# Buffers that outlive their stage, loads asked for a stage ahead, and row spreads set among the products of the first tile

## The chip, the cores and the metric

The kernel runs on one core of a Trainium2 chip. A core has five engines that run side by side and meet only at semaphores: TensorE (PE, matmuls and transposes into PSUM), VectorE (DVE), ScalarE (ACT), GpSimd (POOL) and SyncE (SP). SP here only issues transfers and waits; 16 DMA engines carry them out. The metric is the device time of one launch in microseconds (us); lower is better. The median before is 1430.51 us over 3 runs (1430.42 to 1431.55).

## The reference

One layer (DEPTH is 1), float32 throughout, for a prompt of 1024 new frames and a "sample" of 32 frames that continue a running stream with 2048 cached positions. D is 1024.

```
mod = silu(c) @ w_ada + b_ada                    # shift, scale, gate rows, one set for the prompt, one for the sample
h   = rmsnorm(x) * (1 + scale) + shift
u   = h @ w_in                                   # stick-breaking q, k, v; latent q; latent kv; rotary key
o_sb  = stick_breaking_attention(q_sb, k_sb, v_sb)       # 8 heads of 64, strictly causal
o_mla = softmax_attention(q_mla, k_mla, v_mla)           # 8 heads, key 96 wide, causal by chunks of 64
x   = x + gate_a * (concat(o_sb, o_mla) @ w_out)
h2  = rmsnorm(x) * (1 + scale_m) + shift_m
x   = x + gate_m * moe(h2)      # top-1 of 4 groups, then top-2 of its 8 experts, 32 gated MLPs of width 256
```

For the sample the keys and values are the 2048 cached ones followed by the 32 new ones. Outputs are the new x of both streams and the new keys, values and latents.

## The kernel before, in words

The program is a chain of stages, each a function with one block in which every engine has its own written list of instructions. At the end of a block all engines meet at a barrier, so no instruction of a stage starts before the last one of the stage ahead, but a transfer that was issued may land later. Nothing schedules the work: the order is the order of the code, and waits on semaphores do the rest. Stages, in order:

- **A and B** (phase_a, phase_b): modulation rows, then the projections of nine row tiles (eight of the prompt, 128 rows each, and the sample). They store the transposed queries and keys in DRAM (qs_dram, ks_dram, qm_dram), and leave on chip the latent keys kT_m, the values (v_sb, v_m) and w_kvb.
- **C** (phase_cd, L732): the sample's attention over the cache. Its first half is a loop over 16 tiles of cached rows, its second half runs the softmax and stick-breaking weights through products (L1017 to L1026 on PE). The results are gathered in c_o [32, 1024]. At its end SP waits for all of c_o, stores it to o_dram (L853) and waits until the store has landed (L854).
- **E** (phase_e, L1220): the prompt's attention, 32 units (8 row tiles t, 4 head pairs p). A unit's stick-breaking part is: scores by PE (L1342), tanh by ACT, `left` by POOL (L1306), a scan by DVE (L1495), transposes by PE (L1376) and a product (L1396). Its softmax part runs beside it. PE starts unit n's scores ahead of unit n-1's transposes and products. Each tile needs its keys and queries on chip (L1283 to L1285, two buffers in turn), and POOL, ahead of the first `left`, turns the values into differences of neighbours (L1297), for which it waits for all nine transfers of vprev (the values shifted by one row):

```python
            pool.wait_ge(prev_in, 16 * (PT + 1))
            differences(0); differences(1)
            for n in range(NU): left(n); scale(n); ...
```

- **Between E and F** all semaphores made so far are cleared by POOL and a second barrier of all engines follows (retire_semaphores, L119).
- **F** (phase_fr, L1526): for nine tiles (prompt tile 0, the sample, prompt tiles 1 to 7) the product with w_out (`project`, 16 matmuls of 512 columns per tile, each counted twice in the profile), residual, norm, routing, and the lists of rows for each expert. PE, DVE and ACT pipeline it: while PE multiplies tile n, DVE and ACT finish tile n-1. Ahead of the tiles, eight rows of 1024 numbers (shift, scale, gate of both streams) are spread over all 128 partitions: PE turns one (`spread`, 8 transposes, L1662), DVE or ACT copies it out of PSUM (L1822, L1766), through three PSUM areas C[0], C[1], B in turn. w_out and the sample's rows o are loaded when F starts (L1612, L1614).
- **G** (phase_g, L1978): 26 blocks of experts, weights streamed through six slots. Slots 0 and 1 are filled during F, the other transfers start with G. Each expert's weights are three transfers of 1 MB. For each block SP loads the list of its rows (L2094), POOL gathers the rows and scatters the results.

The listing below gives the functions that the change touches, with the line numbers of the profile.

## Time and profile before

| | us |
|---|---|
| median of 3 runs | 1430.51 |
| the profiled execution | 1429.0 |
| its span in the profile | 1427.4 |
| first transfer of E issued at | 589.70 |
| first instruction of F at | 885.39 |
| first transfer of G issued at | 1070.98 |

Busy over the span: PE 1244.9 us (87%), DVE 708.4 (50%), ACT 379.3 (27%), POOL 210.6 (15%). PE's busy time holds stages with different limits, and pipelined matmuls count as busy from start to modelled end; what a change in one stage can move is read from the waits in that stage. All times below are from the start of the profiled span; the 1.6 us between span and execution time lie outside it.

### The profile page before, as it was taken

How to read it: one execution, taken by the hardware profiler on the slowest of the kernel's cores; microseconds unless marked ns; L12 is line 12 of the kernel's file. 1: busy time of each engine (PE TensorE's matmuls, PEld its weight loads, DVE VectorE, ACT ScalarE, POOL GpSimd, SP SyncE). 2: the span in 40 equal slices, each digit the busy share in tenths (PEclk: the TensorE clock that was granted, in tenths of full speed). 3: DMA queues.
4: the chain of work that ended last, by engine and by line, in shares of the span. 5: the costliest groups of instructions: out<-in, count | busy, mean ns of one | idle time of the engine just before them, and what ended most of it. 6: DMA issues, size and time to landing. Idle time of an engine off the chain costs nothing. (4 is left out here: it accounts for less than half of the span.)

```text
span 1427.4 us, 18529 instructions
## 1 busy us (share of the span) xinstructions
PE 1244.9 (87%) x6710; PEld 713.5 (50%) x6711; DVE 708.4 (50%) x1379; ACT 379.3 (27%) x842; POOL 210.6 (15%) x247
## 2 busy tenths in 40 slices
PE   6499999999948996499999998899945999989885
PEld 2355555555425665365666667455533444444441
DVE  0144444555445766266666674456651444434432
ACT  1112222222223443165554444133320000000000
POOL 0000000000000001153333222011112222221222
PEclk8699999999979997799999999999957999999997
DMA  8712111110119870421111001562109999999962
GB/s 311 279 34 60 59 37 52 59 48 29 45 39 301 287 247 2 115 53 27 27 27 27 2 1 54 171 257 93 74 30 363 354 370 378 371 351 339 349 230 33
DMA packets 111882, 213.61 MB, mean 150 GB/s; under 512 B 22353, under 2 KB 72643, under 8 KB 99522
## 3 DMA queue, kind: packets, MB, share of 16 engines
q1 hardware_dynamic: 103650, 195.32, 38.4%
q0 software_dynamic: 8160, 17.34, 4.9%
q8 instruction: 45, 0.74, 0.2%
q14 instruction: 27, 0.22, 0.0%
HBM read 186.74 MB, written 35.84 MB: 156 GB/s over the span
## 5 line engine op out<-in xcount | busy, mean ns | idle before, releaser
L2056 PE MATMUL g_GU<-w_gu,g_xT 128*128 128x512 f32 (+1 forms) x512 | 184.8, 597 | 2.1 <-DVE g_xT L2262 1.4
L401 PE MATMUL b_U<-w_in_sb,b_hT 128*128 128x512 f32 x384 | 168.6, 592 | 0.0
L2056 PEld LDWEIGHTS g_GU<-w_gu,g_xT 128*128 128x128 f32 (+1 forms) x512 | 73.3, 172 | 95.2 <-issue 94.4
L1676 PE MATMUL f_C<-f_wo,oT 128*128 128x512 f32 x256 | 114.7, 602 | 1.1 <-ACT gate_m L1766 1.1
L401 PEld LDWEIGHTS b_U<-w_in_sb,b_hT 128*128 128x128 f32 x384 | 71.2, 190 | 80.9 <-issue 80.8
L2071 PE MATMUL g_Y<-w_down,g_hT 128*128 128x512 f32 (+1 forms) x256 | 99.1, 617 | 0.5 <-issue 0.5
L1495 DVE TENSOR_TENSOR_SCAN e_stick<-e_stick 128x128 f32<-128x128 f32 (+7 forms) x64 | 86.6, 1374 | 5.9 <-POOL e_stick L1306 5.9
L401 PE MATMUL b_UL<-w_in_sb,b_hT 128*128 128x384 f32 (+2 forms) x272 | 80.6, 456 | 2.7 <-DVE b_hT L617 2.7
L2266 DVE TENSOR_TENSOR g_sig<-g_GU,g_sig 128x256 f32<-128x256 f32 x26 | 11.0, 424 | 139.5 <-ACT g_sig L2234 139.5
L1676 PEld LDWEIGHTS f_C<-f_wo,oT 128*128 128x128 f32 x256 | 48.1, 193 | 56.4 <-issue 55.0
L1361 PE MATMUL e_Z<-kT_m,e_q_m 96*128 96x512 f32 (+3 forms) x192 | 73.7, 511 | 0.0
L1314 POOL TENSOR_SCALAR e_w<-e_w,e_sm 128x128 f32<-128x128 f32 (+7 forms) x64 | 47.2, 748 | 150.4 <-DVE e_sm L1508 150.4
L401 PEld LDWEIGHTS b_UL<-w_in_sb,b_hT 128*128 128x128 f32 (+1 forms) x272 | 51.6, 190 | 32.3 <-issue 5.8
L1501 DVE TENSOR_REDUCE e_sm<-e_Z 128x1 f32<-128x128 f32 (+7 forms) x64 | 46.4, 746 | 41.5 <-PE e_Z L1363 41.0
L2036 POOL DMA_INDIRECT y<-g_y,g_li x26 | 41.6, 1598 | 166.6 <-DMA y<-g_y,g_li 87.5
L858 POOL MEMSET c_qbd<- 128x256 f32 x1 | 0.3, 312 | 420.5 <-POOLq L279 420.5
L2234 ACT ACTIVATE g_sig<-g_GU 128x256 f32<-128x256 f32 x26 | 10.0, 385 | 187.0 <-PE g_GU L2056 187.0
L2071 PEld LDWEIGHTS g_Y<-w_down,g_hT 128*128 128x128 f32 (+1 forms) x256 | 37.4, 179 | 44.3 <-issue 43.7
L2049 PE MATMUL g_X<-ident,g_xg 128*128 128x128 f32 x208 | 31.1, 298 | 28.2 <-DMA g_xg<-h_dram,g_li 28.2
L1487 DVE TENSOR_SCALAR e_uT<-e_TA 128x512 f32<-128x512 f32 (+1 forms) x48 | 31.0, 645 | 45.1 <-PE e_TA L1376 44.9
L1435 ACT ACTIVATE e_stick<-e_Z 128x128 f32<-128x128 f32 (+7 forms) x64 | 38.2, 649 | 50.9 <-PE e_Z L1345 50.9
L1342 PE MATMUL e_Z<-e_keys,e_q_s 64*128 64x512 f32 (+3 forms) x192 | 40.6, 528 | 12.1 <-DMA e_q_m<-qm_dram 11.6
(368 smaller groups left out, 2063.8 us busy)
## 6 DMA issues: line engine op xcount, KB each, us to landing
w_gu<-w_gate SPq DMA_DIRECT2D x32, 1024.0 KB, 12.0
w_gu<-w_up SPq DMA_DIRECT2D x32, 1024.0 KB, 27.7
w_down<-w_down SPq DMA_DIRECT2D x32, 1024.0 KB, 25.2
c_ckv<-w_ada SPq DMA_DIRECT2D x16, 1024.0 KB, 5.5
w_in_sb<-w_in SPq DMA_DIRECT2D x3, 2048.0 KB, 16.5
x_sb<-x_prompt SPq DMA_DIRECT2D x8, 512.0 KB
values<-w_ada SPq DMA_DIRECT2D x2, 2048.0 KB, 11.1
wa_late<-w_ada SPq DMA_DIRECT2D x2, 2048.0 KB, 19.2
```

Of the source, the lines that this page charges most:

```text
L401: end = nc.tensor.matmul(dst[0:T, 0:c1 - c0], lhsT=hT[:, k, 0:T], rhs=g.w_in[:, k, c0:c1], start=k == 0, stop=k == KD - 1)
L1314: nc.gpsimd.tensor_scalar(part, part, sm[:, n % 2, 4 + hh:5 + hh], 1.0, ALU.mult, ALU.mult).then_inc(scaled, 1)
L1342: nc.tensor.matmul(Z[:, hh, at + c:at + c1], lhsT=q_s[r, b, p, :], rhs=keys[r, p, c:c1], start=True, stop=c1 < W)
L1361: nc.tensor.matmul(Z[:, hh, at + c:at + c1], lhsT=q_m[:, b, h, :], rhs=g.kT_m[:, h, c:c1], start=True, stop=c1 < W)
L1435: nc.scalar.activation(stick[:, n % 2, hh, 0:W], Z[:, hh, at:at + W], ACT.Tanh, scale=0.5 * SB_SCALE).then_inc(tanh_done, 1)
L1495: nc.vector.tensor_tensor_scan(back, back, back, 1.0, ALU.mult, ALU.bypass).then_inc(scan_done, 1)
L1501: nc.vector.tensor_reduce(sm[:, n % 2, hh:hh + 1], Z[:, hh, at:at + (t + 1) * P], AX.X, ALU.max, negate=True).then_inc(max_done, 1)
L1676: end = nc.tensor.matmul(C[n % 2][:, c * 512:(c + 1) * 512], lhsT=g.oT[:, k, i * P:(i + 1) * P], rhs=wo[:, k, c * 512:(c + 1) * 512], star ...
L2036: nc.gpsimd.indirect_dma_start(out=io["y"][:, :], in_=rows, in_offset=None, out_offset=bass.IndirectOffsetOnAxis(ap=li[:, 0:1], axis=0), b ...
L2049: end = nc.tensor.transpose(X[:, k * P:(k + 1) * P], rows[:, k, :], g.ident[:])
L2056: end = nc.tensor.matmul(GU[h * n:h * n + n, :], lhsT=xT[:, k, h * n:h * n + n], rhs=wgu[s][:, :, k, :], start=k == 0, stop=k == KD - 1, t ...
L2071: end = nc.tensor.matmul(Y[b][h * n:h * n + n, c * 512:(c + 1) * 512], lhsT=hT[:, b, k, h * n:h * n + n], rhs=wd[s][:, k, c * 512:(c + 1) ...
```

## The change

It does five things.

1. **Loads of E's first two tiles in C.** Keys, stick-breaking queries and latent queries of tiles 0 and 1 get buffers that are allocated ahead of C and shared with it: the keys lie where C keeps its cached latents (`key_region`), the queries where C works (`work`). C's SP issues the six transfers behind waits for C's last read of the cached latents (`pv` 2) and of the work area (`prob` 2). E's own SP list starts with the nine transfers of vprev. E's weights `w` lie in `work` too, and `uT` where w_kvb was.
2. **The sample's rows stay on chip.** C writes them into `o_s`, which F reads; the store, its wait and the load are gone.
3. **w_out in E.** Its place is `first_region`, where kT_m lies until the last latent scores; E's SP issues the two transfers behind that (`zm_mm` at its end). In G the same region is weight slot 2.
4. **Clearing semaphores.** POOL clears those of A to C at the end of its list in E; the clear and the second barrier between E and F are gone. E's own are not cleared.
5. **Row spreads among products.** F spreads two rows, turns the sample's rows, and sets the other six pairwise between the parts of tile 0's product and behind it, through B and C[1].

The diff, cut to its core:

```diff
+def load_queries(nc, g, sp, t):
+    b, rows = t % 2, slice(t * P, (t + 1) * P)
+    sp.dma_start(g.q_s[:, b], g.qs_dram[:, :, rows].rearrange("a p t -> p a t")).then_inc(g.q_in[b], 16)
+    sp.dma_start(g.q_m[:, b], g.qm_dram[:, :, rows].rearrange("h p t -> p h t")).then_inc(g.q_in[b], 16)
+
+def load_keys(nc, g, sp, t):
+    b, rows = t % 2, slice(t * P, (t + 1) * P)
+    sp.dma_start(g.keys[:, :, rows], g.ks_dram[:, :, rows].rearrange("a p t -> p a t")).then_inc(g.q_in[b], 16)
...
@@ phase_cd @@
-        ckv_s = m.sb("c_ckv", [P, PTILES, KR])
-        work = m.sb("c_work", [P, 5632])
+        ckv_s = g.key_region[:].rearrange("p (t n) -> p t n", n=KR)
+        work = g.work
-        o_s = m.sb("c_o", [DEC, D])
+        o_s = g.o_s
...
-            sp.wait_ge(o_done, 2)
-            sp.wait_ge(om_out, 2)
-            sp.dma_start(g.o_dram[SEQ:TOK, :], o_s[:]).then_inc(st_o, 16)
-            sp.wait_ge(st_o, 16)
+            sp.wait_ge(pv, 2)
+            for t in range(2):
+                load_keys(nc, g, sp, t)
+            sp.wait_ge(prob, 2)
+            for t in range(2):
+                load_queries(nc, g, sp, t)
@@ phase_e @@
-        q_s = m.sb("e_q_s", [P, 2, PAIRS, P])
-        q_m = m.sb("e_q_m", [MK, 2, MH, P])
-        keys = m.sb("e_keys", [P, PAIRS, SEQ])
+        q_s, q_m, keys = g.q_s, g.q_m, g.keys
-        w = m.sb("e_w", [P, 2, SEQ])
-        uT = m.sb("e_uT", [P, 2 * PT, P])
+        w = g.work[:, 24 * P:40 * P].rearrange("p (a n) -> p a n", a=2)
+        uT = g.w_kvb[:].rearrange("p k (j t) -> p (k j) t", t=P)
...
-            for t in range(PT):
-                b, rows = t % 2, slice(t * P, (t + 1) * P)
-                if t >= 2:
-                    sp.wait_ge(zm_mm, 2 * (t - 1) * PAIRS)
-                sp.dma_start(keys[:, :, rows], ...)
-                sp.dma_start(q_s[:, b], ...)
-                sp.dma_start(q_m[:, b], ...)
-                if t == 0:
-                    for i in range(1, PT):
-                        sp.dma_start(vprev[:, i, :], ...)
+            for i in range(1, PT):
+                sp.dma_start(vprev[:, i, :], io["o_v_p"][i * P - 1:(i + 1) * P - 1, :]).then_inc(prev_in, 16)
+            for t in range(2, PT):
+                sp.wait_ge(zm_mm, 2 * (t - 1) * PAIRS)
+                load_keys(nc, g, sp, t)
+                load_queries(nc, g, sp, t)
+            w_out = io["w_out"].rearrange("(k p) n -> p k n", p=P)
+            sp.wait_ge(zm_mm, 2 * NU)
+            for c in range(2):
+                sp.dma_start(g.wo[:, :, c * 512:(c + 1) * 512], w_out[:, :, c * 512:(c + 1) * 512]
+                             ).then_inc(g.wo_in[c], 16)
...
+            nc.clear_and_free_semaphores(g.retired)          # POOL, behind the last scale(n)
@@ phase_fr @@
-        BANKS = [C[0], C[1], B]
+        BANKS = [B, C[1], B, C[1], B, C[1], C[1], B]
...
-            sp.dma_start(o[:], g.o_dram[SEQ:TOK, :]).then_inc(o_in, 16)
-            for c in range(2):
-                sp.dma_start(wo[:, :, c * 512:(c + 1) * 512], ...).then_inc(w_in[c], 16)
...
-                if s >= 3:
-                    pe.wait_ge(row_act if s % 2 == 0 else row_dve, (s - 3) // 2 + 1)
+                earlier = [r for r in range(s) if BANKS[r] is BANKS[s]]
+                if earlier:
+                    pe.wait_ge(row_act if earlier[-1] % 2 else row_dve, earlier[-1] // 2 + 1)
...
-            for s in range(3):
-                spread(s)
+            spread(0)
+            spread(1)
             sample_turned()
-            for s in range(3, len(SPREADS)):
-                spread(s)
             for n in range(NT + 2):
                 if n < NT:
-                    if n < 2:
-                        pe.wait_ge(row_act, 4)
-                        pe.wait_ge(row_dve, 4)
-                    else:
+                    if n >= 2:
                         pe.wait_ge(x2_done, n - 1)
                     if side:
-                        pe.wait_ge(w_in[0], 16)
-                        pe.wait_ge(w_in[1], 16)
+                        pe.wait_ge(row_dve, 4)
                         sample_projected(n).then_inc(pr_mm, 1)
                     else:
                         project(n, 0, range(KD))
                         if n == 0:
+                            spread(2)
+                            spread(3)
                             pe.wait_ge(w_in[1], 16)
                         project(n, 1, range(4))
+                        if n == 0:
+                            spread(4)
+                            spread(5)
                 if 1 <= n <= NT:
                     turned(n - 1)
                 if n < NT and not side:
                     project(n, 1, range(4, KD)).then_inc(pr_mm, 1)
+                    if n == 0:
+                        spread(6)
+                        spread(7)
...
-            for s in range(0, 3, 2):
-                spread_out(s)
+            spread_out(0)
             constants()
-            for s in range(4, len(SPREADS), 2):
+            for s in range(2, len(SPREADS), 2):
                 spread_out(s)
@@ program @@
+        g.first_region = m.sb("first_region", [P, MH * TOK])
+        g.kT_m = g.first_region[0:MK, :].rearrange("p (h t) -> p h t", h=MH)
+        g.wo = g.first_region[:, 0:KD * D].rearrange("p (k n) -> p k n", k=KD)
...
-        retire_semaphores(nc)
...
+        part = g.first_region[:, 0:2 * KD * DE].rearrange("p (w k n) -> p w k n", w=2, k=KD)
+        g.w_gu.append(part)
```

How it moves instructions is shown at three places.

On SP's list at the seam of C and E, before (`c_o` are the sample's rows, the `UNCONDITIONAL_BRANCH` rows are the end of one stage and the start of the next):

```order
L850 DMA c_ckv<-cache_mla_ckv 128x16x256 [waits c_sum_mm]
L853 DMA o_dram<-c_o 32x1024 [waits c_om_out,c_o_done]
L734 UNCONDITIONAL_BRANCH [waits c_st_o]
L1275 UNCONDITIONAL_BRANCH [waits barrier_Pool_Activation_PE_DVE_SP_release]
L1277 DMA e_vprev<-o_v_p 112x512
L1278 DMA e_vprev<-o_v_p 15x512
L1283 DMA e_keys<-ks_dram 128x4x128
L1284 DMA e_q_s<-qs_dram 128x4x128
L1285 DMA e_q_m<-qm_dram 96x8x128
L1288 DMA e_vprev<-o_v_p 128x512 x7
L1283 DMA e_keys<-ks_dram 128x4x128
```

The same place of SP's list in the changed kernel (`key_region` and `work` are the shared buffers):

```order
L855 DMA key_region<-cache_mla_ckv 128x16x256 [waits c_sum_mm]
L128 DMA key_region<-ks_dram 128x4x128 [waits c_pv]
L128 DMA key_region<-ks_dram 128x4x128
L122 DMA work<-qs_dram 128x4x128 [waits c_prob]
L123 DMA work<-qm_dram 96x8x128
L122 DMA work<-qs_dram 128x4x128
L123 DMA work<-qm_dram 96x8x128
L739 UNCONDITIONAL_BRANCH
L1280 UNCONDITIONAL_BRANCH [waits barrier_Pool_Activation_PE_DVE_SP_release]
L1282 DMA e_vprev<-o_v_p 112x512
L1283 DMA e_vprev<-o_v_p 15x512
L1285 DMA e_vprev<-o_v_p 128x512 x7
```

Six loads moved from E's list to the end of C's, the store of the sample's rows is gone, and the seven large transfers of vprev are no longer behind three loads.

On SP's list at the seam of E and F, before:

```order
L1601 UNCONDITIONAL_BRANCH
L1612 DMA f_o<-o_dram 32x1024
L1614 DMA f_wo<-w_out 128x8x512 x2
L1610 DMA f_xr<-x_prompt 128x1024
L1610 DMA f_xr<-x_sample 32x1024
```

and in the changed kernel:

```order
L1293 DMA first_region<-w_out 128x8x512 x2
L1229 UNCONDITIONAL_BRANCH
L1608 UNCONDITIONAL_BRANCH
L1615 DMA f_xr<-x_prompt 128x1024
L1615 DMA f_xr<-x_sample 32x1024
```

The output weights moved across the stage's end, and the rows of x stand first in F.

On PE's list at the start of F, before (`f_C<-ident,...` and `f_B<-ident,...` with modT or scale_m are row spreads, `f_K<-ident,f_o` turns the sample's rows, `f_C<-f_wo,oT` are tile 0's products, `f_C<-f_wo,f_oT` the sample's):

```order
L1662 MATMUL f_C<-ident,modT 128x128 x8
L1662 MATMUL f_C<-ident,scale_m 128x128 x8
L1662 MATMUL f_B<-ident,modT 128x128 x8
L1669 MATMUL f_K<-ident,f_o 128x32 x8
L1662 MATMUL f_C<-ident,modT 128x128 x8
L1662 MATMUL f_C<-ident,scale_m 128x128 x8
L1662 MATMUL f_B<-ident,modT 128x128 x8
L1662 MATMUL f_C<-ident,modT 128x128 x16
L1676 MATMUL f_C<-f_wo,oT 128x512 x16
L1685 MATMUL f_C<-f_wo,f_oT 32x256 x32
L1699 MATMUL f_B<-ident,f_h 128x128 x8
```

and in the changed kernel, up to the sample's products (32 matmuls at L1687 follow):

```order
L1665 MATMUL f_B<-ident,modT 128x128 x8
L1665 MATMUL f_C<-ident,scale_m 128x128 x8
L1671 MATMUL f_K<-ident,o_s 128x32 x8
L1678 MATMUL f_C<-first_region,oT 128x512 x8
L1665 MATMUL f_B<-ident,modT 128x128 x8
L1665 MATMUL f_C<-ident,modT 128x128 x8
L1678 MATMUL f_C<-first_region,oT 128x512 x4
L1665 MATMUL f_B<-ident,scale_m 128x128 x8
L1665 MATMUL f_C<-ident,modT 128x128 x8
L1678 MATMUL f_C<-first_region,oT 128x512 x4
L1665 MATMUL f_C<-ident,modT 128x128 x8
L1665 MATMUL f_B<-ident,modT 128x128 x8
```

Two spreads instead of eight now stand ahead of the first product, four among its parts, and two between it and the sample's product.

## Rows read from the trace of the kernel before

**Rows 1.** Stages E and G (from:to, length, busy per engine, clock share, DMA share, GB/s).

```profile
589.70:885.40 295.70, 261.22 (x2240) 180.63 (x2240) 178.62 (x240) 144.10 (x336) 99.50 (x137) 0.97 0.12 33
...
1070.90:1427.40 356.50, 312.11 (x1028) 146.23 (x1028) 143.80 (x208) 21.27 (x53) 82.65 (x62) 0.93 0.87 314
```

**Rows 2.** The page's transfer rate in 40 slices of the span.

```profile
GB/s 311 279 34 60 59 37 52 59 48 29 45 39 301 287 247 2 115 53 27 27 27 27 2 1 54 171 257 93 74 30 363 354 370 378 371 351 339 349 230 33
```

**Rows 3.** Timeline at C's end, DVE and SP (start, length, instruction, idle before).

```profile
571.61 0.48 DVE L1181 TENSOR_SCALAR c_pcn<-c_D,c_sm 128x256 f32<-128x256 f32 x1 [5.47 <-PE c_E L1003]
...
587.36 0.35 SPq L853 DMA_DIRECT2D o_dram<-c_o  x1
587.45 0.17 DVE L1216 TENSOR_TENSOR scale_m<-scale_m,vecT 128x16 f32<-128x16 f32 x1
...
589.70 0.34 SPq L1277 DMA_DIRECT2D e_vprev<-o_v_p  x1
...
592.10 3.88 SPq L1288 DMA_DIRECT2D e_vprev<-o_v_p  x7
```

**Rows 4.** Transfers by line (count, KB each, us to landing).

```profile
o_dram<-c_o SPq DMA_DIRECT2D x1, 128.0 KB, 1.9
```

**Rows 5.** Timeline at E's start, PE and POOL.

```profile
597.96 0.80 PE L1342 MATMUL e_Z<-e_keys,e_q_s 64*128 64x128 f32 x4 [11.61 <-DMA e_q_m<-qm_dram]
...
602.56 2.48 POOL L1297 TENSOR_TENSOR values<-values,e_vprev 128x512 f32<-128x512 f32 x2 [12.34 <-DMA e_vprev<-o_v_p]
...
606.21 0.69 PE L1376 MATMUL e_TA<-ident,e_stick 128*128 128x128 f32 x2 [3.43 <-DVE e_stick L1495]
```

**Rows 6.** Four stretches, three of E's start and one of F (columns as rows 1).

```profile
591.70:593.70 2.00, 0.00 (x0) 0.00 (x0) 0.00 (x0) 0.00 (x0) 0.00 (x0) 0.50 0.80 212
597.70:599.70 2.00, 1.74 (x10) 1.46 (x11) 0.00 (x0) 0.45 (x2) 0.00 (x0) 0.50 1.05 387
606.20:611.10 4.90, 4.70 (x25) 3.05 (x26) 1.99 (x8) 2.22 (x10) 3.79 (x9) 0.50 0.00 0
893.00:895.00 2.00, 1.05 (x8) 0.85 (x8) 2.00 (x2) 0.00 (x0) 0.00 (x0) 1.00 1.05 391
```

**Rows 7.** Issue to landing, tile vprev.

```profile
DMA to landing us min/median/max: 2.4/5.7/6.9
```

**Rows 8.** Issue to landing, tile wo (w_out).

```profile
DMA to landing us min/median/max: 9.4/12.0/14.6
```

**Rows 9.** Timeline at E's end, PE's last latent scores, ACT and SP.

```profile
865.70 1.93 PE L1361 MATMUL e_Z<-kT_m,e_q_m 96*128 96x512 f32 x4
...
882.96 0.28 ACT L1465 ACTIVATE oT<-e_OM 128x128 f32<-128x128 f32 x1 [1.47 <-PE e_OM L1396]
...
885.39 0.34 SPq L1612 DMA_DIRECT2D f_o<-o_dram  x1
```

**Rows 10.** Timeline of PE in F.

```profile
885.45 1.06 PE L1662 MATMUL f_C<-ident,modT 128*128 128x128 f32 x8 [2.53 <-PEq L123]
...
888.18 0.68 PE L1669 MATMUL f_K<-ident,f_o 32*128 32x32 f32 x8
...
896.15 14.00 PE L1676 MATMUL f_C<-f_wo,oT 128*128 128x512 f32 x32 [1.11 <-ACT gate_m L1766]
910.08 3.66 PE L1685 MATMUL f_C<-f_wo,f_oT 128*32 128x256 f32 x64
917.01 1.09 PE L1699 MATMUL f_B<-ident,f_h 128*128 128x128 f32 x8 [3.27 <-DVE f_h L1867]
...
922.65 12.15 PE L1676 MATMUL f_C<-f_wo,oT 128*128 128x512 f32 x24
...
956.92 10.57 PE L1676 MATMUL f_C<-f_wo,oT 128*128 128x512 f32 x24
```

**Rows 11.** Timeline of DVE in F, copies and first residual.

```profile
893.81 1.21 DVE L1822 COPY gate_m<-f_C 128x1024 f32<-128x1024 f32 x1
910.19 1.22 DVE L1853 TENSOR_TENSOR f_x<-f_C,f_rows 128x1024 f32<-128x1024 f32 x1 [15.16 <-PE f_C L1676]
```

More of the change, by code:

```diff
@@ L2407, in program @@
         mixed.close()
[L2408 removed]
+        part = g.first_region[:, 0:2 * KD * DE].rearrange("p (w k n) -> p w k n", w=2, k=KD)
+        g.w_gu.append(part)
+        g.w_down.append(g.first_region[:, 2 * KD * DE:2 * KD * DE + 2 * D].rearrange("p (k n) -> p k n", n=D))
+        for b in range(FIXED + 1, 6):
             weight_slot(b)
```

49 lines of the change are left out of this document (23 added, 26 removed).

## The prediction, as it was made before the changed kernel ran

> **What bounds the kernel now.** I read the page's busy shares first, then each stage's windows, then the waits at the three places where the change works: the seam of C and E, the seam of E and F, the first tiles of F. The reader is to see that there is no one bound. In E, PE is busy 261.22 of 295.70 us and transfers use a share of 0.12 [rows 1], and its waits gather at the stage's start: E is PE-paced, and what comes earlier at its start comes earlier at its end. F's tiles are PE products one behind the other [rows 10]. G is paced by transfers, at a DMA share of 0.87 [rows 1] and 339 to 378 GB/s in its full slices [rows 2]. Its first transfer goes out at 1070.98, behind F, with the same bytes to move. So a microsecond taken off at either seam or at F's start is a microsecond off the end, one to one, as long as G keeps its rate. The profiled execution took 1429.0 us, 1.5 under the median of 1430.51; the sum is made against 1429.0, and 1.5 is added at its end.
>
> **The seam of C and E, and E's start.** Before: C's last engine work is DVE's at 587.45 + 0.17 = 587.62. The store of the sample's rows starts at 587.36 [rows 3] and lands 1.9 later [rows 4], 589.26. E's first issue is at 589.70, so the barrier takes 0.44. Without the store the barrier stands behind DVE: 587.62 + 0.44, E's first issue at about 588.05, 1.65 sooner.
>
> PE's first scores wait 11.61 us for keys and queries [rows 5]. Now these go out ahead. DVE reads the last product of the cached latents at 571.61 [rows 3]; from there on the six transfers (1.79 MB) may go. Even at the slowest rate at hand, 212 GB/s [rows 6], they take 8.4 us and land by 582, under C's last products, with nothing queued behind them on SP. So PE's 11.61 goes, and what is late next is vprev: PE's first transposes start at 606.21, behind POOL's two differences (2.48), `left` and the scan. POOL starts the differences at 602.56 after 12.34 us of waiting for vprev [rows 5], 12.86 behind the first issue. From POOL's start to PE's restart it is 3.65, and nothing in these 3.65 is changed.
>
> So the term hangs on when vprev lands. Before, its seven large transfers stood behind three loads and were issued from 592.10 on, 0.555 us each (3.88 for seven) [rows 3]. Now they follow the two small ones, which took 592.10 minus 589.70 less the three loads, 0.87. Their 1.835 MB flow alone. In the busiest stretch there the transfers ran at 387 GB/s, in F at 391 [rows 6]. Taking 389: 0.87 + 1.9 until the first bytes land (the one short landing that the trace has by itself [rows 4]) + 4.7 = 7.5 behind the first issue, 595.55. PE's restart: 595.55 + 3.65 = 599.2, a gain of **7.0 us**. From above: at the pace of issue, the seventh goes out at 0.87 + 6 × 0.555 = 4.2 and lands 2.4 later, the fastest vprev landing [rows 7]; that is 6.6, a gain of 7.9. From below: at the mean of 212 and 387 GB/s, 300, it is 8.9, a gain of 5.6; and if vprev took the same 12.86 as before (rival A), 1.65. I take 7.0, the row of a stretch in which several transfers were in flight, as they will be.
>
> The Trainium skill (DMA: Bandwidth & Descriptors, "Where 436 GB/s comes from") speaks against the rate: transfers between HBM and SBUF are bound by the HBM side at about 358 GB/s per core. By that figure, an estimate, vprev lands 0.4 later and the gain here is 6.6. The rows show 387 and 391 in two stretches [rows 6] and 378 over a whole slice [rows 2], so I stay with the trace.
>
> Clock: PE restarts at a granted clock of 0.50 (1.2 GHz) and holds it from 606.20 to 611.10, 4.70 of 4.90 busy [rows 6]. Behind it there was a long idle PE before; now PE does unit 0's and 1's scores right behind the barrier (606.21 − 3.43 − 597.96 = 4.8 us of work before [rows 5]) and then waits again, some 6 us, for vprev. I leave these 4.9 us of low clock as they are. Bounds: no low clock at all gives back half of 4.9, 2.45; a low clock as long as from 597.96 to 611.10, 13.1 us, costs half of the 8.2 added, 4.1.
>
> **The seam of E and F.** ACT's last copy ends at 882.96 + 0.28 = 883.24, F's first issue is at 885.39 [rows 9]: 2.15 us for two barriers and a clear. One barrier took 0.44 above. POOL's clear now stands in E behind its last `scale`, which PE's last transposes and products still follow, so these hide it. Gain **1.7 us**. Bounds: 0, if the clear itself holds POOL past ACT's end, and 2.15.
>
> w_out: its region is free behind the last latent scores, 865.70 + 1.93 = 867.63 [rows 9]. It took 9.4 to 14.6 us to land [rows 8], so it is there by 882.3, and the first product needs it some 2.5 us into F, at 886.2. Nothing stands behind these issues on SP's list in E, and E's transfers are few [rows 1]. The cover is 3.9 us; each microsecond beyond that is paid.
>
> **F's start.** Before: tile 0's product ends and the sample's starts at 910.08, which is 24.69 behind F's start at 885.39 [rows 9, 10]. In these stand eight spreads, three before the sample's turn at (888.18 − 885.45) / 3 = 0.91 each, waits for copies among and behind them (the last 1.11 [rows 10]), and 13.93 of products (896.15 to 910.08). After: 0.06 + 2 × 0.91 + 0.68 (the turn) + 13.93 + 4 × 0.91 = 20.1. That is 4.56 less. The copies out (1.21 on DVE [rows 11]) have a half product, some 7 us, to run under, so PE should not wait for them.
>
> But spreads 6 and 7 now stand behind tile 0's product, and DVE's list has the copy of spread 6 ahead of tile 0's residual. Before, the residual started 0.11 behind the product (910.19 [rows 11]). Now it waits for 0.91 + 1.21 = 2.12: 2.0 later. PE's sample product (3.66) waits for the same copy but is done before the residual chain, which took 917.01 − 910.19 = 6.82, comes back to PE's transposes of h2 [rows 10]. The point that counts is this start of transposes: before 31.62 into F, after 20.1 + 2.12 + 6.82 = 29.1. Gain **2.5 us**. Bounds: behind these transposes the routing (3.63) and the next products (12.15, where later ones take 10.57 [rows 10]) run at a low clock. PE idles there as long as before, so I leave it. If it went, 1.6 + at most half of 3.63 would come on top, 3.4; another 24 products at that level cost 1.6.
>
> **Sum.** 7.0 + 1.7 + 2.5 = 11.2: 1429.0 − 11.2 = 1417.8 for a profiled execution, 1419.3 against the median. Stage G is taken at its old length.
>
> **Rivals.**
> A. vprev lands no sooner behind the first issue than before, 12.86 us. For it: the range of its landings goes up to 6.9 [rows 7], and nine transfers at once may slow each other. Against: three loads and three more (1.79 MB) that flowed between them are gone. Gain 1.65 + 1.7 + 2.5 = 5.9: 1424.6. Chance 0.10.
> B. F's start gives nothing, as DVE's and ACT's copies or the low clock hold PE among the parts of the product: waits of 2.5 us in all. For it: a copy takes longer (1.21) than a spread (0.91), and two spreads stand together. Against: they use two areas, and DVE and ACT share them. Gain 7.0 + 1.7: 1421.8; with the clock's 4.1 lost too, 1425.9. Chance 0.10.
> C. The low clock at either place goes, as PE's gaps are shorter: 2.45 + 3.4 on top, or one of them: 1413.5 to 1417. For it: PE is idle for 6 us in place of 11.61 and 3.43. Against: the clock was still at 0.50 at 606 us, though PE had worked from 597.96 on. Chance 0.09.
> D. The change doesn't bring w_out early: if its transfers take double the 14.6 at E's end, they land at 896.8 against the 886.2 needed, and 10.6 of the gain is gone: 1429.9, no change. Nothing in the trace speaks for such a landing. Chance 0.03.
> E. Slower: G's rate. One weight slot of G lies in another place now, and all of G hangs on one rate. It moves 314 GB/s × 356.5 us = 112 MB; at 359, the mean of its eight full slices, that is 312 us. A rate 3.6% lower eats the 11.2, and from 4.5% on the kernel is slower. At the slowest full slice's 339 throughout (5.6%), it takes 18.7 more: 1438. For it: the slices differ by 11% among themselves. Against: sizes and order of these transfers are the same. Chance 0.03.
>
> **How the numbers follow.** Forecast 0.65, with a range of its own from 1416.5 to 1421.5 (gains of 5.6 and 7.9 in place of 7.0, and half of a clock term either way). A, B, C, D, E as above. The range from 1414 to 1425 holds A and B and most of C. What a measurement of this kernel can tell from no change is about 0.2%, 2.9 us: faster means below 1427.6. Faster: forecast, A, B and C, less 0.01 for B with further losses, 0.93. Same: D and that 0.01, 0.04. Slower: E, 0.03.
>
> **What would show it.** In the changed kernel's trace: E's first issue some 0.4 behind C's last DVE work and PE's scores right behind it; POOL's differences 7.5 us and PE's transposes 11.2 us behind that issue (A: 12.9 and 16.5); F's first work about 0.45 behind ACT's last copy of E; no wait of PE for w_out; tile 0's product ending 20.1 us into F, its residual starting 2.1 later and the transposes of h2 at 29.1; G as long as before, 356.5 us. Wrong would be: any new wait of PE among the first products, a longer stretch at 0.50 than 4.9 us at E's start, or a G whose slices show less than 339 GB/s.

## The result, and the profile after

The changed kernel takes 1425.45 us (median of 20 runs, 1422.06 to 1429.94), the kernel before 1430.79 in runs beside it: a ratio of 0.9963, 95% interval 0.9954 to 0.9972, so 5.3 us less (4.0 to 6.6). Forecast were 11.2 less, 1419.3, and a range that ended at 1425. The profiled execution took 1426.64 us, its span 1425.0.

| | before | forecast | after | after, second profile |
|---|---|---|---|---|
| C's last DVE work ends | 587.62 | 587.62 | 591.85 | 592.57 |
| E's first issue | 589.70 | 588.05 | 592.35 | 593.07 |
| POOL's differences, behind that issue | 12.86 | 7.5 | 9.41 | 9.93 |
| PE's first transposes | 606.21 | 599.2 | 605.41 | 606.65 |
| F's first PE work | 885.45 | | 886.23 | 886.26 |
| PE's transposes of h2, behind F's first PE work | 31.56 | 29.0 | 28.83 | 28.83 |
| G's first issue | 1070.98 | 1059.8 | 1069.88 | 1070.27 |
| G's length | 356.4 | 356.4 | 355.1 | 355.7 |

So F's first tile and G did as forecast, and the gain at the seam of C and E never arrived: C itself ends four to five us later. Timeline of SP in the changed kernel from the end of C on (start, length, instruction), which answers to [rows 3]:

```profile
572.12 0.94 SPq L128 DMA_DIRECT2D key_region<-ks_dram  x2
573.10 0.51 SPq L122 DMA_DIRECT2D work<-qs_dram  x1
573.65 0.50 SPq L123 DMA_DIRECT2D work<-qm_dram  x1
574.20 0.89 SPq L122 DMA_DIRECT2D work<-qs_dram  x1
575.13 0.50 SPq L123 DMA_DIRECT2D work<-qm_dram  x1
592.35 0.35 SPq L1282 DMA_DIRECT2D e_vprev<-o_v_p  x1
592.75 0.42 SPq L1283 DMA_DIRECT2D e_vprev<-o_v_p  x1
593.23 4.73 SPq L1285 DMA_DIRECT2D e_vprev<-o_v_p  x7
```

The six loads go out where they were meant to. PE over the same time, in brackets its idle time ahead and what ended it:

```profile
580.55 0.63 PE L1018 MATMUL c_F<-w_kvb_sb,c_pcT 128*32 128x64 f32 x8 [0.47 <-ACT c_pcT L1101]
583.10 0.93 PE L1018 MATMUL c_F<-w_kvb_sb,c_pcT 128*32 128x64 f32 x8 [1.91 <-issue]
583.96 1.12 PE L980 MATMUL c_A<-ident,c_z 128*128 128x128 f32 x4
...
592.39 0.49 PE L1349 MATMUL e_Z<-key_region,work 64*128 64x128 f32 x4 [1.81 <-PEq L739]
...
605.41 0.69 PE L1383 MATMUL e_TA<-ident,e_stick 128*128 128x128 f32 x2 [9.11 <-DVE e_stick L1502]
```

In the kernel before, the same product and the transposes behind it were:

```profile
579.57 1.08 PE L1011 MATMUL c_F<-w_kvb_sb,c_pcT 128*32 128x64 f32 x16 [0.47 <-ACT c_pcT L1094]
580.58 0.65 PE L973 MATMUL c_A<-ident,c_z 128*128 128x128 f32 x4
```

In the middle of this one product PE now waits 1.91 us for "issue", that is for nothing that the rows of the other engines show. Behind it the transposes take 1.12 us in place of 0.65. The second thing to see is at E's start: PE's wait of 11.61 for the queries [rows 5] is gone, as forecast, but 9.11 us of another wait stand behind the scores, in place of 3.43.

Stretches of the changed kernel (from:to, length, busy per engine, clock share, DMA share, GB/s):

```profile
573.00:580.50 7.50, 6.01 (x171) 4.83 (x171) 2.75 (x9) 1.58 (x3) 0.00 (x0) 1.00 1.08 243
581.00:583.00 2.00, 0.19 (x4) 0.03 (x1) 0.00 (x0) 0.00 (x0) 0.00 (x0) 1.00 0.00 1
583.50:586.50 3.00, 3.00 (x16) 2.50 (x15) 1.10 (x2) 0.53 (x1) 0.00 (x0) 0.50 0.03 5
593.50:620.50 27.00, 17.51 (x88) 11.47 (x88) 6.96 (x24) 8.87 (x36) 9.58 (x21) 0.50 0.37 111
1069.80:1424.90 355.10, 309.82 (x1028) 145.51 (x1028) 143.90 (x208) 21.22 (x53) 84.11 (x62) 0.93 0.87 315
```

The loads fill the 16 DMA engines from 573.0 to 580.5 (share 1.08); PE stands still right behind them, and then runs at half clock (0.50, 1.2 GHz) for 3 us. At E's start the low clock, which before was over at 611.9, lasts to 620.8. Stage G (last row) is as before [rows 1].

The end of E and the start of F, SP, ACT and DVE:

```profile
870.39 0.99 SPq L1293 DMA_DIRECT2D first_region<-w_out  x2
...
886.18 0.35 SPq L1615 DMA_DIRECT2D f_xr<-x_prompt  x1
```
```profile
885.64 0.28 ACT L1472 ACTIVATE oT<-e_OM 128x128 f32<-128x128 f32 x1 [1.47 <-PE e_OM L1403]
```
```profile
907.11 1.22 DVE L1826 COPY gate_m<-f_C 128x1024 f32<-128x1024 f32 x1 [3.96 <-PE f_C L1665]
908.25 1.21 DVE L1857 TENSOR_TENSOR f_x<-f_C,f_rows 128x1024 f32<-128x1024 f32 x1
```

and PE there, which answers to [rows 10]:

```profile
886.23 1.06 PE L1665 MATMUL f_B<-ident,modT 128*128 128x128 f32 x8 [0.64 <-PEq L1229]
887.13 1.04 PE L1665 MATMUL f_C<-ident,scale_m 128*128 128x128 f32 x8
888.09 0.68 PE L1671 MATMUL f_K<-ident,o_s 32*128 32x32 f32 x8
888.70 7.13 PE L1678 MATMUL f_C<-first_region,oT 128*128 128x512 f32 x16
...
906.03 1.04 PE L1665 MATMUL f_C<-ident,modT 128*128 128x128 f32 x8
...
908.39 3.66 PE L1687 MATMUL f_C<-first_region,f_oT 128*32 128x256 f32 x64 [0.44 <-DVE gate_m L1826]
915.06 1.97 PE L1701 MATMUL f_B<-ident,f_h 128*128 128x128 f32 x8 [3.02 <-DVE f_h L1871]
```

PE's idle time at this seam is 0.64 in place of 2.53, no wait for w_out shows, and the products run through from 888.70.

### The profile page after: what moved, and what is told of

It reads as the page before. It is cut to its first block and busy times, and to the rows that moved or that the text cites. A ratio compares the mean times of both kernels' runs of the same rounds, so it can differ in the third digit from the quotient of the medians.

```text
span 1425.0 us, 18514 instructions
## 1 busy us (share of the span) xinstructions
PE 1246.9 (87%) x6710; PEld 715.8 (50%) x6711; DVE 708.8 (50%) x1379; ACT 379.2 (27%) x842; POOL 211.8 (15%) x247
## 5 line engine op out<-in xcount | busy, mean ns | idle before, releaser
L2059 PE MATMUL g_GU<-w_gu,g_xT 128*128 128x512 f32 (+1 forms) x432 | 163.7, 597 | 2.3 <-DVE g_xT L2265 1.4
L1678 PE MATMUL f_C<-first_region,oT 128*128 128x512 f32 x256 | 115.0, 602 | 0.0
L2059 PEld LDWEIGHTS g_GU<-w_gu,g_xT 128*128 128x128 f32 (+1 forms) x432 | 64.2, 172 | 80.8 <-issue 80.3
L2074 PE MATMUL g_Y<-w_down,g_hT 128*128 128x512 f32 (+1 forms) x216 | 86.4, 611 | 0.5 <-issue 0.5
L1678 PEld LDWEIGHTS f_C<-first_region,oT 128*128 128x128 f32 x256 | 48.0, 193 | 54.1 <-issue 53.9
L1368 PE MATMUL e_Z<-first_region,work 96*128 96x512 f32 (+3 forms) x192 | 74.8, 518 | 0.0
L1320 POOL TENSOR_SCALAR work<-work,e_sm 128x128 f32<-128x128 f32 (+7 forms) x64 | 47.0, 745 | 152.5 <-DVE e_sm L1515 152.5
L1494 DVE TENSOR_SCALAR w_kvb_sb<-e_TA 128x512 f32<-128x512 f32 (+1 forms) x48 | 31.0, 645 | 45.3 <-PE e_TA L1383 45.0
L1464 ACT ACTIVATE work<-e_Z,e_sm 128x128 f32<-128x128 f32 (+7 forms) x64 | 47.0, 740 | 19.9 <-DVE e_sm L1508 19.0
L2052 PEld LDWEIGHTS g_X<-ident,g_xg 128*128 128x128 f32 x208 | 28.5, 195 | 42.7 <-DMA g_xg<-h_dram,g_li 31.1
## 6 DMA issues: line engine op xcount, KB each, us to landing
first_region<-w_gate SPq DMA_DIRECT2D x5, 1024.0 KB, 10.9
```

What stands on the lines that cost most here:

```text
L1320: nc.gpsimd.tensor_scalar(part, part, sm[:, n % 2, 4 + hh:5 + hh], 1.0, ALU.mult, ALU.mult).then_inc(scaled, 1)
L1368: nc.tensor.matmul(Z[:, hh, at + c:at + c1], lhsT=q_m[:, b, h, :], rhs=g.kT_m[:, h, c:c1], start=True, stop=c1 < W)
L1464: nc.scalar.activation(w[:, hh, to:to + W], Z[:, hh, at:at + W], ACT.Exp, bias=sm[:, n % 2, hh:hh + 1], accum_out=sm[:, n % 2, 2 + hh:3 + ...
L1494: nc.vector.tensor_scalar(uT[:, 4 * i:4 * i + len(blocks), :], T[slot(n, 0, i) % 2][:, 0:len(blocks) * P].rearrange("p (j t) -> p j t", t= ...
L1678: end = nc.tensor.matmul(C[n % 2][:, c * 512:(c + 1) * 512], lhsT=g.oT[:, k, i * P:(i + 1) * P], rhs=wo[:, k, c * 512:(c + 1) * 512], star ...
L2052: end = nc.tensor.transpose(X[:, k * P:(k + 1) * P], rows[:, k, :], g.ident[:])
```

## The experiments

Three questions: does the stall in C come from the six loads; what holds PE 9.11 us at E's start; is the longer low clock a part of the change. The theory in short: the loads under C's end delay PE's own instructions, vprev lands later than I had it, and the length of the low clock is chance. The rival: stall by chance, and a low clock that follows from the new order of work.

All but before_again were built from the changed kernel. The marks of all runs, each read from its own trace as above (the stall is PE's wait for "issue" in C's second c_F product; the low clock of E's start ends where the granted clock leaves 0.50):

| run | ratio to before (95%) | stall | C's end | E's first issue | transposes behind it | low clock until |
|---|---|---|---|---|---|---|
| before | 1 | none | 587.62 | 589.70 | 16.51 | 611.9 |
| before_again | | none | 588.20 | 590.27 | 16.14 | 619.1 |
| changed | 0.9963 (0.9954 to 0.9972) | 1.91 | 591.85 | 592.35 | 13.06 | 620.8 |
| after_again | | 3.56 | 592.57 | 593.07 | 13.58 | 619.1 |
| loads_back | 0.9947 (0.9934 to 0.9960) | none | 587.84 | 588.34 | 16.50 | 618.9 |
| queries_first | 0.9934 (0.9922 to 0.9947) | none | 589.08 | 589.59 | 13.15 | 610.7 |
| queries_first_again | | none | 589.40 | 589.90 | 12.99 | 618.0 |
| less_ahead | 0.9924 (0.9911 to 0.9937) | 0.27 | 588.34 | 588.84 | 13.03 | 608.8 |
| vprev_split | 0.9886 (0.9872 to 0.9901) | 2.17 | 592.85 | 593.35 | 5.25 | 611.4 |
| both | 0.9879 (0.9864 to 0.9893) | none | 588.36 | 588.86 | 5.28 | 609.1 |
| both_busy_seam | 0.9884 (0.9868 to 0.9900) | none | 587.66 | 588.56 | 5.21 | 611.4 |
| pe_warm | 0.9944 (0.9928 to 0.9961) | 2.72 | 591.09 | 591.59 | 15.27 | 602.2 |
| pe_warm_again | | 1.36 | 589.16 | 589.65 | 13.82 | 598.1 |
| spreads_back | 0.9972 (0.9960 to 0.9983) | 3.27 | 593.04 | 593.54 | 13.59 | 620.1 |

**The loads back in E (loads_back).** The first hunk is in C, the second in E, where vprev's seven large transfers stand behind tile 0's loads again.

```diff
-            sp.wait_ge(pv, 2)
-            for t in range(2):
-                load_keys(nc, g, sp, t)
-            sp.wait_ge(prob, 2)
-            for t in range(2):
-                load_queries(nc, g, sp, t)
...
-            for t in range(2, PT):
+            for t in range(PT):
```

> The changed kernel with its six loads of keys and queries put back to E's start, in the order of before; all else as changed. Theory (the loads under C's end cost more than they give: PE stalled 1.91 us in C behind them and ran at half clock for 4 us, and PE's scores, come earlier, only lengthen the low clock): no stall of PE in C, C's last DVE work 3.2 us sooner, PE's transposes about 16.5 us behind E's first issue, the low clock over at about 610, E's end some 4 us sooner than with the loads ahead: 1421 against 1425.5. Rival (the loads ahead are worth what the prediction said, and the rest of the change gave little): 5 us slower than the changed kernel, 1430.

Measured: a ratio of 0.9947, 7.6 us under before (0.0053 of 1430.8), some 2 us better than with the loads ahead where the theory had 4, and the intervals just overlap. The rival, 5 us slower, is out. No stall, C's end at 587.84. The loads ahead gave PE nothing in time (transposes at 604.84 here, 605.41 and 606.65 with them). The low clock did not end at 610 as I had put it, but at 618.9.

**The same loads in another order (queries_first).**

```diff
-            sp.wait_ge(pv, 2)
-            for t in range(2):
-                load_keys(nc, g, sp, t)
             sp.wait_ge(prob, 2)
             for t in range(2):
                 load_queries(nc, g, sp, t)
+            sp.wait_ge(pv, 2)
+            for t in range(2):
+                load_keys(nc, g, sp, t)
```

> The changed kernel with C's six loads in another order: the four of queries as soon as the work area is free (some 566 us), the two of keys behind the last product of the cached latents. Theory (PE's instructions arrive in pieces of 16 KB, and a piece that was due at 577 waited behind 1.79 MB of loads): the loads are over before 577, no stall of PE and no dip of its clock in C, C's end 3.2 us sooner, 1422.3. Rival (the stall of 1.91 us is chance, or goes with the loads wherever they are): same time, 1425.5, and a stall of PE in this trace too or none in the traces of the other kernels that keep the loads as changed.

Measured: no stall, no low clock in C, C's end at 589.08, 4.1 us better than the changed kernel by the ratios (0.9934 against 0.9963). What the stall waits for can be seen in the kernel before, where no data moves at this time. Three pieces stand alone there, 33 GB/s over half a us, 16.5 KB each:

```profile
577.50:578.00 0.50, 0.50 (x52) 0.50 (x44) 0.00 (x0) 0.00 (x0) 0.00 (x0) 1.00 0.12 33
581.00:581.50 0.50, 0.50 (x7) 0.43 (x4) 0.33 (x2) 0.00 (x0) 0.00 (x0) 1.00 0.15 33
586.00:586.50 0.50, 0.35 (x16) 0.15 (x8) 0.08 (x1) 0.00 (x0) 0.00 (x0) 1.00 0.15 33
```

In queries_first the loads are over by 576 and the first pieces come undisturbed, at 578.5 and 582.5:

```profile
566.80:573.00 6.20, 5.95 (x27) 4.51 (x26) 0.70 (x4) 0.21 (x1) 0.00 (x0) 1.00 0.89 208
574.00:575.50 1.50, 1.33 (x14) 1.00 (x11) 0.57 (x1) 0.13 (x1) 0.00 (x0) 1.00 1.03 304
578.50:579.00 0.50, 0.50 (x52) 0.50 (x44) 0.00 (x0) 0.00 (x0) 0.00 (x0) 1.00 0.16 33
582.50:583.00 0.50, 0.50 (x6) 0.40 (x4) 0.33 (x2) 0.00 (x0) 0.00 (x0) 1.00 0.15 33
```

In the second profile of the changed kernel the piece that belongs to 577 or 578 is seen behind the loads, at 581.5, while PE already stands (it goes on at 584.11):

```profile
572.50:580.50 8.00, 6.46 (x179) 5.18 (x176) 2.86 (x8) 1.58 (x3) 0.00 (x0) 1.00 1.05 225
581.50:582.00 0.50, 0.00 (x0) 0.00 (x0) 0.00 (x0) 0.00 (x0) 0.00 (x0) 1.00 0.14 33
582.00:584.00 2.00, 0.00 (x0) 0.00 (x0) 0.00 (x0) 0.00 (x0) 0.00 (x0) 1.00 0.00 0
```

The profile itself says what these pieces are. It lists the traffic by queue (packets, MB, share of the 16 engines), and one queue is named "instruction". From 577 to 580 it is all that moves in the kernel before:

```profile
q8 instruction: 1, 0.02, 2.1%
```

In the changed kernel the same 3 us hold data alone, and its piece comes from 580 to 583, at 580.36:

```profile
q1 hardware_dynamic: 1399, 0.70, 122.1%
```
```profile
q8 instruction: 1, 0.02, 2.7%
```

Over all profiles the delay of this piece is the stall. It starts 5.8 to 6.0 us behind DVE's read of the last product of the cached latents in the eight profiles with a stall of 0.27 us or none. In the six others it starts 7.77 (changed), 9.54 (after_again), 8.13 (vprev_split), 8.81 (pe_warm), 7.35 (pe_warm_again) and 9.35 (spreads_back) behind it. That is 1.4 to 3.6 later, and each delay agrees with the stall of its row in the table within 0.2. So the piece had no time to spare, and what it loses behind the loads PE loses too.

The Trainium skill (Runtime: NRT & Kernel Launch, "Instruction fetch mechanics") tells that each engine's instructions are fetched by DMA in blocks of 16 KiB, a cost that is mostly hidden. The size agrees with the rows; hidden it was here only while no load stood ahead of it.

**Half the loads (less_ahead).** The first hunk is in C, the second in E.

```diff
             sp.wait_ge(pv, 2)
-            for t in range(2):
-                load_keys(nc, g, sp, t)
+            load_keys(nc, g, sp, 0)
             sp.wait_ge(prob, 2)
-            for t in range(2):
-                load_queries(nc, g, sp, t)
+            load_queries(nc, g, sp, 0)
...
-            for t in range(2, PT):
-                sp.wait_ge(zm_mm, 2 * (t - 1) * PAIRS)
+            for t in range(1, PT):
+                if t >= 2:
+                    sp.wait_ge(zm_mm, 2 * (t - 1) * PAIRS)
```

> The changed kernel, but only tile 0's keys and queries are asked for in C (0.9 MB in place of 1.79); tile 1's stand behind vprev's transfers in E. Theory (a piece of PE's instructions, due some 6 us behind the first load, waits until the loads have landed): half the bytes are over before it, so no stall in C (0 to 0.5 us in place of 1.9 to 2.7), no dip of the clock there, E's first issue some 3 us sooner and E as before: about 3 us less than the changed kernel (ratio to before 0.994). Rival (any load at that place stalls PE, or the order queries-keys alone mattered): a stall of about 2 us as in the changed kernel, ratio 0.996.

Measured: a stall of 0.27, ratio 0.9924, 5.6 us better than the changed kernel. That is more than the 3 expected; some of it may be the low clock, which ended early in this profile (608.8). At the same place and in the same order, half the bytes leave almost no stall:

```profile
572.50:576.50 4.00, 3.18 (x31) 2.43 (x28) 1.47 (x3) 1.20 (x2) 0.00 (x0) 1.00 0.85 229
577.50:578.00 0.50, 0.50 (x51) 0.50 (x43) 0.00 (x0) 0.00 (x0) 0.00 (x0) 1.00 0.18 33
```

So the stall goes with the loads, by their end: it is there in all six profiles with 1.84 MB behind 571.6 (1.36 to 3.56 us), and in none of the others beyond 0.27.

**POOL waits for two transfers of vprev, not for nine (vprev_split).**

The seven large transfers count up a semaphore of their own, prev_rest.

```diff
...
-            pool.wait_ge(prev_in, 16 * (PT + 1))
+            pool.wait_ge(prev_in, 32)
...
             differences(0)
-            differences(1)
             for n in range(NU):
                 t, p = UNITS[n]
                 left(n)
                 scale(n)
-                if p == 0 and t + 2 < PT:
-                    differences(t + 2)
+                if p == 2 and t + 1 < PT:
+                    if t == 0:
+                        pool.wait_ge(prev_rest, 16 * (PT - 1))
+                    differences(t + 1)
```

> The changed kernel, where POOL waits for the two small transfers of vprev alone ahead of the first differences, and for the other seven behind the scale of unit 2; differences of tile t+1 stand behind unit 2 of tile t. Theory (vprev's last landing holds PE for 9.1 us, and this gap keeps its clock at half): PE's first transposes 5.3 us behind E's first issue in place of 13.1, and the low clock ends some 14 us behind PE's first scores, at 607 in place of 621: 7.8 + 3.1 sooner, 1414.6. Rival 1 (the clock comes back no sooner behind the restart than now): 7.8 sooner, 1417.7. Rival 2 (nine transfers share the engines, the first two land no sooner than the last): 1424 to 1425.5. As the loads in C are as changed, the stall of PE in C should show again (theory) or be gone (chance).

Measured: ratio 0.9886, 16.3 us under before and 11.0 under the changed kernel; the theory had 10.9. PE's transposes start 5.25 us behind the first issue, and the stall in C is there as before (2.17). The theory's clock step was off, though: the low clock ended at 611.4, 18 us behind the first scores and not 14. Rival 1 (7.8 us less, a ratio of 0.991) lies just outside the interval; how much of the rest is the clock's stays open. POOL in this run:

```profile
593.35 0.51 POOL L1299 MEMSET e_vprev<- 1x512 f32 x1 [44.33 <-POOLq L739]
596.17 1.26 POOL L1304 TENSOR_TENSOR values<-values,e_vprev 128x512 f32<-128x512 f32 x1 [2.30 <-DMA e_vprev<-o_v_p]
```

2.30 us of waiting in place of 8.90: rival 2 is out. With the queries and keys on chip, the seven large transfers of vprev were what held the start of E for all but these 2.3 us.

**Matmuls in the gap (pe_warm).**

```diff
                 if early:
                     latents(n)
+                if n == 1:
+                    for _ in range(9):
+                        nc.tensor.matmul(OM[:, 0:512], lhsT=g.ident[0:MK, :], rhs=g.kT_m[:, 0, 0:512], start=True, stop=True)
                 if n:
                     sticks_turned(n - 1)
```

> The changed kernel with nine matmuls more on PE (96x512, results not used) between the scores of unit 1 and the first transposes, in the gap of 9.1 us. Theory (the gap keeps the clock at half until 621): PE stays busy from its first scores on, the clock is back at about 607, 14 us behind them; 3.5 to 7 us sooner, 1419 to 1422. Rival (the low clock ends by itself or by the work behind the restart, whatever stood ahead): the low stretch ends at about 621 and the time stays at 1425.5, or is up to 1 us longer as the matmuls run past the restart.

Measured: ratio 0.9944, 2.7 us better than the changed kernel, less than the 3.5 to 7 expected, and the intervals overlap. The clock came back early, as the theory had it, and the rival (low until about 621) is out: it was back at 602.2, with the nine matmuls still to run until 607.0, past POOL's work, so that the transposes started 15.27 behind the first issue. Behind them E took 274.8 us to ACT's last copy, and 275.0 in the second profile below; in the twelve other profiles that is 277.0 to 281.0. So the low clock behind the transposes is worth some 2 to 6 us in these traces.

**The two cures together (both), and with a busy seam (both_busy_seam).** "both" holds the diffs of queries_first and vprev_split; the second adds

```diff
             products(3, 1)
+            for _ in range(2):
+                nc.tensor.matmul(E[:, 0:512], lhsT=g.ident[0:MK, :], rhs=g.kT_m[:, 0, 0:512], start=True, stop=True)
```

> The changed kernel with the queries asked for first in C and vprev split as in the run before. Theory (two losses that are apart): the ratio is that of the split alone, 0.9886, less 3.2 us, 0.9864, and E's first issue lies near 589.6 in place of 593.4. Rival (the time that C wins is lost again at E's start, as PE then waits longer for vprev): ratio as the split alone.

> As the run named both, with two matmuls more (96x512, not used) at the end of PE's work in C, where PE otherwise idles some 2 us at the stage's seam. Theory (the clock falls because PE idles at the seam): the clock stays at 1.00 over E's start, 17 us of low clock go, up to 8 us less than both. Rival (the clock falls for what PE does over a longer time at the end of C, idle of 2 us or not): it falls at about 590 to 594 all the same, and the time is that of both, or up to 1 us more as the two matmuls run past the last work of DVE.

Measured: "both" has a ratio of 0.9879, the lowest of all runs, 17.3 us under before. Its transposes start at 594.14, 4.5 sooner than with the split alone (598.60), but the two ratios don't tell 0.9886 from the 0.9864 expected: the interval holds both. In the traces the time does reach G, which starts 4.3 us sooner with both (1058.24 against 1062.52); but G itself took 356.9 us in place of 354.9, and its length lies anywhere from 354.9 to 357.1 in the 14 profiles. The matmuls at the seam changed nothing: PE's idle time there went from 1.81 to 0.30 us, the clock fell at 594 all the same, and the theory of the idle seam falls. The stretch around it, in both_busy_seam:

```profile
588.60:594.00 5.40, 3.13 (x26) 2.27 (x26) 1.69 (x7) 1.59 (x9) 2.40 (x5) 1.00 0.72 233
594.50:611.00 16.50, 16.08 (x84) 10.57 (x84) 6.91 (x22) 8.17 (x31) 5.90 (x16) 0.50 0.33 100
```

The second row also speaks against the reason that the theory of pe_warm gave, a gap in PE's work: here PE is busy for 16.08 of 16.50 us, and the clock stays at 0.50 throughout. The added matmuls of 512 columns brought it back early; that it was by closing the gap isn't shown.

**The spreads back (spreads_back).** The four hunks of the diff that move the spreads, undone:

```diff
+        BANKS = [C[0], C[1], B, C[0], C[1], B, C[0], C[1]]
...
+            for s in range(3):
+                spread(s)
             sample_turned()
+            for s in range(3, len(SPREADS)):
+                spread(s)
...
-                            spread(2)
-                            spread(3)
```

> The changed kernel with the eight row spreads put back ahead of the first product, through three areas in turn; all else as changed. Theory (the spreads among the products give what the trace shows, 31.56 less 28.83 us from F's first work to the transposes of h2): 2.7 us more than the changed kernel, ratio 0.998. Rival (the next wait of F swallows it): same ratio as the changed kernel, 0.996.

Measured: 31.57 us from F's first work to the transposes of h2, where the profiles with the new order of spreads all show 28.83 or 28.84: 2.7 in the trace. The ratio is 0.9972, 1.3 us more than the changed kernel, in the middle between theory (0.998) and rival (0.996); the intervals don't part them. The traces show where a part of the 2.7 can go. Behind the transposes of h2 PE's clock is low for a time (first the changed kernel, then spreads_back):

```profile
914.40:924.60 10.20, 8.42 (x28) 6.47 (x29) 8.28 (x16) 3.75 (x5) 0.00 (x0) 0.50 0.43 143
```
```profile
920.50:927.20 6.70, 6.44 (x20) 4.89 (x21) 4.99 (x7) 2.94 (x5) 0.00 (x0) 0.50 0.36 105
```

It lasts 6.8 us in all three profiles with the spreads ahead, and in four of the eleven with the new order; in the other seven it lasts 10.2. From the transposes of h2 to G's first issue it is 153.8 to 154.0 us with the spreads ahead, and 154.8 and 155.2 in the changed kernel's two profiles: 0.8 to 1.4 of the 2.7 is lost again there.

**Second profiles.** Four kernels once more, unchanged, one execution each.

> The kernel before, once more, for a second profile. Theory (where the clock comes back at E's start differs by chance from one execution to the next, by several us; the stall of PE in C does not): C ends near 587.6 with no stall of PE among the last products, PE's restart 16.5 us behind E's first issue, and the low clock ends anywhere between 609 and 621. Rival (the low clock's length follows from the order of work at E's start): it ends within 1 us of 611.7 as in the first profile.

> The changed kernel, once more, for a second profile. Theory: a stall of PE of 1.9 to 3.3 us in C behind the six loads again, C's end at 591 to 593, PE's restart 13.1 us behind E's first issue; the low clock ends anywhere between 609 and 621. Rival (length from the order of work): it ends within 1 us of 620.8, and 3.5 us of what the change lost are its own.

> The run queries_first once more, for a second profile. Theory: no stall in C, C's end at 587.6 to 589.1, restart 13.1 us behind E's first issue, the end of the low clock by chance between 609 and 621. Rival: at 610.7 again, within 1 us.

> The run pe_warm once more, for a second profile. Theory (without a gap in PE's work the clock comes back early): low clock over by about 602 to 605, as the first time at 602.2. Rival (that was chance too): it ends anywhere from 602 to 621.

Measured: the stall is there again with the loads (3.56, a little above the 1.9 to 3.3 expected, and 1.36) and not without. The low clock of the kernel before ended at 619.1 and no longer at 611.9, that of queries_first at 618.0 and no longer at 610.7; that of the changed kernel at 619.1 after 620.8. So its length is no mark of the change by these profiles. Only with the nine matmuls in the gap it was over early both times, at 602.2 and 598.1. The low stretches of before_again and of pe_warm_again:

```profile
592.00:619.00 27.00, 17.03 (x88) 11.48 (x88) 6.55 (x23) 8.15 (x33) 8.80 (x19) 0.50 0.58 160
```
```profile
591.50:598.00 6.50, 6.46 (x16) 3.46 (x15) 0.00 (x0) 0.86 (x5) 0.00 (x0) 0.50 0.83 293
```

## Why the prediction was wrong

**Where it failed: the term of 7.0 us at the seam of C and E.** PE's first transposes were put at 599.2; they came at 605.41 and 606.65, against 606.21 and 606.41 in the two profiles of before. By the means (606.0 against 606.3) the term was worth 0.3. Two steps of it missed:

- *"They take 8.4 us and land by 582, under C's last products, with nothing queued behind them on SP."* The transfers behaved so (573.0 to 581; they are 1.84 MB and not 1.79, 8.7 us at that rate, which changes nothing). But I took the queue of SP for the only thing that could stand behind them. PE's instructions came through the same 16 DMA engines, and PE stood 1.91 and 3.56 us; behind that it ran at half clock for 3.4 us. (The half clock doesn't always follow: in the two profiles of pe_warm the stall was 2.72 and 1.36, and the clock stayed at 1.00 until E.) C ended at 592.2 by the mean of two, 4.6 behind the 587.62 that the sum used; in the profiles without the stall it ended at 587.6 to 589.4. (Some 0.5 of the 4.6 was there ahead of the first load: DVE read the last product at 572.59 and 571.96, in before at 571.61 and 572.00.) The prediction should have given this step a price: it costed an edit at nothing for which it named a cover, and never asked which other transfers the covered engine needed in that time. The trace of before had them, as 33 GB/s in half a us and as a queue named "instruction".
- *vprev 7.5 us behind the first issue.* It was 9.41 and 9.93. The start was about right; the end was not. Stretches from vprev's first bytes on, in the changed kernel:

```profile
592.50:596.00 3.50, 3.50 (x24) 2.65 (x24) 0.58 (x2) 1.79 (x8) 0.37 (x1) 0.65 0.64 159
596.00:600.00 4.00, 0.30 (x2) 0.00 (x0) 0.00 (x0) 0.00 (x0) 0.00 (x0) 0.50 1.01 362
600.00:601.50 1.50, 0.00 (x0) 0.00 (x0) 0.00 (x0) 0.00 (x0) 0.00 (x0) 0.50 0.18 67
```

By 596.0, 3.65 behind the first issue, 0.56 MB had moved: the 0.26 of the two small transfers and 0.30 of the seven large ones. The sum had 0.34 of the seven there by then, so 0.1 us was lost. In the full stretch the rate was 362 and not 389, which costs 0.3 us over the rest. What the sum had no term for is the end: the last 0.1 MB took until about 601.3, at 67 GB/s and with a share of 0.18 of the engines, 1.1 us more than at the full rate, and POOL started 0.4 behind that, at 601.76. Together that is the 1.9. The lower bound at 300 GB/s (8.9) was nearer, and the truth lay below it.

SP's pace isn't the reason: one of its seven issues took 1.94 us here and the others 0.43 at most, but in queries_first, where the longest took 0.71, POOL started 9.50 behind the first issue all the same. Why the last bytes come so slowly is open. As to the rate, the prediction weighed a figure of about 358 from the Trainium skill (DMA: Bandwidth & Descriptors, "Where 436 GB/s comes from"); the 362 over four us lies by it and below the 387 and 391, which were read from 2 us each. But four us in queries_first ran at 386, and a slice of 35.6 us in G of the changed kernel at 373, so the traces don't show that figure as a limit.

Together: 599.2 + 4.6 + 2.2 (9.7 in place of 7.5) = 606.0, the mean of the two profiles.

**The store of the sample's rows.** Its step held: E's first issue came 0.50 behind DVE's last work, 0.43 in the forecast. It was invisible in the sum, as DVE's last work was late.

**The low clock.** I left it as it was, with bounds of 2.45 and 4.1. In the profile after it ended at 620.8 and not at 611.9; the second profile of before ended at 619.1. So it is a term of either sign from one execution to the next, of some 3.6 us by these two profiles (an estimate: half of the 7.2 between the two ends). It was right to give it no price, and wrong to read a size of it from one profile.

**The seam of E and F.** Forecast 1.7; PE's idle time fell from 2.53 to 0.64, 1.9. ACT's end to F's first issue is 885.92 to 886.18, 0.26. w_out was issued at 870.39 and nothing waited for it (rival D out).

**F's start.** Forecast 2.5, and by the same rows 31.56 − 28.83 = 2.7. All profiles with the new order have 28.8; before's second profile had 33.23 (its clock was low for 3.4 us from 888.8 on, among the spreads), so against that one it would be 4.4. What the prediction left as it was, the low clock behind these transposes, took 10.2 us in place of 6.8 in both profiles of the changed kernel and gave about 1 us back, as told above. The step on DVE held as well: the residual starts behind the copy of spread 6, at 908.25. PE's sample product waited 0.44 for that copy, which cost nothing. Rival B is out.

**G.** 355.1 to 355.7 us in place of 356.4: rival E is out. One full slice of the changed kernel did run at 332 GB/s, under the 339 that was named as a sign of E, but the stage was no longer for it.

**The sum.** 0.3 + 1.9 + 2.7 = 4.9, or 6.6 with the 4.4, against 5.3 measured (4.0 to 6.6). That they meet is in part luck, as the three marks leave out the stretches between them. By the means of two profiles each, E behind its first transposes took 1.7 us longer in the changed kernel (279.9 against 278.2), F from h2's transposes to G's first issue 1.1 longer, and G 0.8 less; with F's start at 3.6 by these means all six add up to 3.8, the distance of the profiled spans (1429.3 and 1425.5). Of the rivals, A has the nearest time (1424.6), but its reason was that vprev lands no sooner behind its issue than before, 12.86; it landed 3 us sooner. The cause that decided was in none of the five.

## What to carry to other kernels

A load that is moved under another engine's work is free only if that engine needs no transfer in the meantime, and its own instructions are one: look in the trace of before for the 16 KB pieces of the queue named "instruction", and put the load where it is over ahead of them, or make it smaller. Where one wait covers several transfers, see how many of them the next step needs: a wait for the first two of nine was worth twice the whole change. The time at which the last of several transfers lands is not bytes over the full rate: here the last 5% of the bytes took 1.3 of the 9.4 us. A stretch whose length differs between two profiles of the same kernel is no term of a sum.

## What was not expected of the hardware

PE's wait for its instructions behind data: 1.36 to 3.56 us behind 1.84 MB, 0.27 behind 0.92 MB. PE's low clock (0.50) at E's start began between 590 and 596 and lasted until 608.8 to 620.8 in the twelve profiles without matmuls in the gap, in one of them with PE busy for 16.08 of 16.50 us; its end differed by 7 us between two profiles of one kernel. With nine matmuls of 512 columns in the gap it was over at 598 and 602. Two matmuls at the stage's seam did not keep it from falling.
